# A mixer and mixture-of-experts block on one core: gathers and lists of the first expert units moved, one gate/up pair ahead of the first down product

## What was changed

- The load order is set by a new `load_no`: the first two gate/up loads of expert 1 come ahead of expert 0's four down loads, and TensorE multiplies that pair (`first_pair`) between unit 0's transposes and its down products.
- `next_gathers` spreads quad 1's eight gathers over the units as 0, 3, 3, 2 instead of 2, 2, 2, 2; from the third on, a unit's gathers follow its second down product. Later quads keep two to a unit.
- List 1 is made in unit 3 instead of unit 1 (`lists_in`).
- `tok_src` holds four float32r columns instead of two float32 ones: the token number and a zero, and the RMS factor as a rounded part and a rest. The list product runs on float32r, and `tensor_reduce` adds the two parts of each.

```diff
@@ -255,7 +255,7 @@
         gates = small("gates", [P, NT, NE])
         tok = small("tok", [P, 2, QUAD, 2])
         tok_x = small("tok_x", [P, 1, 2])
-        tok_src = small("tok_src", [P, NT, 2])
+        tok_src = small("tok_src", [P, NT, 4], F32R)
         stat = small("stat", [P, 96])
         halfb = small("halfb", [P, 2 * LB])
         sp = small("sp", [P, 8, LB])
@@ -346,11 +346,32 @@
                 return PAIRS * A + HID_PAIRS + HID_PAIRS // 2 + j - HID_PAIRS
             return PAIRS * A + HID_PAIRS + j + (0 if j < HID_PAIRS // 2 else FC)
 
-        LOADS = sorted((number(k, j), k, j) for k in range(NE) for j in range(PAIRS))
+        def load_no(k, j):
+
+            if k == 0 and j >= HID_PAIRS:
+                return number(k, j) + 2
+            if k == 1 and j < 2:
+                return HID_PAIRS + j
+            return number(k, j)
+
+        LOADS = sorted((load_no(k, j), k, j) for k in range(NE) for j in range(PAIRS))
+
+        def next_gathers(k):
+
+            g, u = k // QUAD, k % QUAD
+            if g + 1 == QUADS:
+                return (), ()
+            split = (0, 0, 3, 6, GROUPS) if g == 0 else (0, 2, 4, 6, GROUPS)
+            ns = tuple(range(GROUPS * (g + 1) + split[u], GROUPS * (g + 1) + split[u + 1]))
+            return ns[:2], ns[2:]
+
+        def lists_in(k):
+
+            return k // QUAD + 1 < QUADS and (k == QUAD - 1 or k % QUAD == 0 and k > 0)
 
         def used(k, count):
 
-            return number(k, count - 1) + 1
+            return load_no(k, count - 1) + 1
 
         def first(h):
             return isinstance(h, int) and h < 2
@@ -518,7 +539,7 @@
                 load_static(n)
             for b in range(2):
                 for f in range(FC):
-                    n = number(B, HID_PAIRS + f)
+                    n = load_no(B, HID_PAIRS + f)
                     if b == 0:
                         at_least(eng, S.pair_used, n - SLOTS + 1)
                     eng.dma_start(w_slot[n % SLOTS][:, :, b * F:(b + 1) * F],
@@ -578,8 +599,8 @@
                 step.done(eng.memset(bias[0:CHUNK, late:late + CHUNK], -1e30))
             step.mark(eng.memset(u_pad[:, 0:CONVW - 1], 0.0))
 
-            step.mark(eng.iota(tok_src[:, :, 0:1].rearrange("p t a -> p (t a)"), [[P, NT]], base=1,
-                               channel_multiplier=1, allow_small_or_imprecise_dtypes=True))
+            step.mark(eng.iota(stat[:, 64:64 + NT], [[P, NT]], base=1, channel_multiplier=1,
+                               allow_small_or_imprecise_dtypes=True))
             step.mark(eng.iota(tok_no[:, :], [[1, TX]], base=1, channel_multiplier=0,
                                allow_small_or_imprecise_dtypes=True))
 
@@ -861,9 +882,8 @@
                                 hidden_out(X, i, tok_x[:, 0, 1:2], i + 1, 2, 1)
                                 y_high(X, i)
                 hidden_out(S, k, tok[:, g % 2, u, 1:2], g + 1, 0, 2)
-                if g + 1 < QUADS:
-                    x_out(GROUPS * (g + 1) + 2 * u)
-                    x_out(GROUPS * (g + 1) + 2 * u + 1)
+                for n in sum(next_gathers(k), ()):
+                    x_out(n)
             y_high(S, A)
             hidden_out(S, B, tok[:, (QUADS - 1) % 2, QUAD - 1, 1:2], QUADS, 7, 2)
             for i in range(2):
@@ -1187,7 +1207,11 @@
                                      op1=ALU.mult).then_inc(members, 1)
             eng.wait_ge(members, 1)
 
-            eng.tensor_copy(tok_src[:, :, 1:2].rearrange("p t a -> p (t a)"), stat[:, HRS:HRS + NT]).then_inc(rstd_listed, 1)
+            rstd = stat[:, HRS:HRS + NT].unsqueeze(2)
+            step.mark(eng.tensor_copy(tok_src[:, :, 0:1], stat[:, 64:64 + NT].unsqueeze(2)))
+            step.mark(eng.memset(tok_src[:, :, 1:2].bitcast(F32), 0.0))
+            step.done(eng.tensor_copy(tok_src[:, :, 2:3], rstd))
+            eng.tensor_tensor(tok_src[:, :, 3:4], rstd, tok_src[:, :, 2:3].bitcast(F32), ALU.subtract).then_inc(rstd_listed, 1)
 
             eng.wait_ge(ranks_done, 1)
             rank = rt[:, 19, :, :]
@@ -1215,7 +1239,8 @@
 
                 eng.wait_ge(U.listed, g + 1)
                 n = tok_t.shape[1]
-                eng.tensor_copy(tok_t, ps[:, LIST_BANK, 0:2 * n].rearrange("p (u a) -> p u a", a=2)).then_inc(U.tok_ready, 1)
+                listed = ps[:, LIST_BANK, 0:4 * n].rearrange("p (u a b) -> p u a b", a=2, b=2)
+                eng.tensor_reduce(tok_t, listed, AX.X, ALU.add).then_inc(U.tok_ready, 1)
 
             def turn_back_list(U, k, g, tok_u):
 
@@ -1314,7 +1339,7 @@
             select_quad(1)
             for k in range(B):
                 g, u = k // QUAD, k % QUAD
-                if (k == 1 or u == 0 and k > 0) and g + 1 < QUADS:
+                if lists_in(k):
                     list_out(S, g + 1, tok[:, (g + 1) % 2, :, :])
                 if k > 0:
                     y_low(S, k - 1)
@@ -1656,8 +1681,8 @@
                     eng.wait_ge(S.sel_twice, NT * (g + 1))
                 for u in range(n):
                     for t in range(NT):
-                        ins = eng.matmul(ps[:, LIST_BANK, 2 * u:2 * u + 2],
-                                         sel_t[:, t, u, :, :].rearrange("p a s -> p (a s)").bitcast(F32),
+                        ins = eng.matmul(ps[:, LIST_BANK, 4 * u:4 * u + 4],
+                                         sel_t[:, t, u, :, :].rearrange("p a s -> p (a s)"),
                                          tok_src[:, t, :], start=(t == 0), stop=(t == NT - 1))
                 ins.then_inc(U.listed, 1)
 
@@ -1765,7 +1790,7 @@
                     gather(1)
                 elif u == 0:
                     eng.wait_ge(S.x_ready, KC * (g + 1))
-                for j in range(HID_PAIRS):
+                for j in range(2 if k == 1 else 0, HID_PAIRS):
                     if k == 0:
                         if j in (2, 4, 6):
                             gather(j)
@@ -1773,9 +1798,9 @@
                         if j == 6:
                             lists(S, 0, sel)
                         eng.wait_ge(S.x_ready, 2 * j + 2)
-                    if (k == 1 or u == 0 and k > 0) and g + 1 < QUADS and j == 1:
+                    if lists_in(k) and j == 1:
                         lists(S, g + 1, sel)
-                    n = number(k, j - j % 2)
+                    n = load_no(k, j - j % 2)
                     if j % 2 == 0:
                         arrived(n)
                         arrived(n + 1)
@@ -1789,28 +1814,40 @@
                             eng.matmul(ps[:, (1, 7)[n % 2], :], ones[0:1, :], fgain_row[:, n * F:(n + 1) * F], start=True,
                                        stop=True).then_inc(fgain_spread, 1)
 
+            def first_pair(k):
+                n = load_no(k, 0)
+                arrived(n)
+                arrived(n + 1)
+                for j in range(2):
+                    hidden(S, lambda kc: x_at(0, kc, k), 0, j, (n % SLOTS, (n + 1) % SLOTS))
+
             def unit_down(k):
-                g, u = k // QUAD, k % QUAD
-                if g + 1 < QUADS:
-                    gather(GROUPS * (g + 1) + 2 * u)
+                early, late = next_gathers(k)
+                for n in early[:1]:
+                    gather(n)
                 turn(S, k, 2)
-                if g + 1 < QUADS:
-                    gather(GROUPS * (g + 1) + 2 * u + 1)
+                for n in early[1:]:
+                    gather(n)
+                if k == 0:
+                    first_pair(1)
                 eng.wait_ge(S.h_ready, k + 1)
                 for f in range(FC):
-                    n = number(k, HID_PAIRS + f)
+                    n = load_no(k, HID_PAIRS + f)
                     arrived(n)
                     down(S, f, n % SLOTS)
+                    if f == 1:
+                        for n in late:
+                            gather(n)
 
             def last_two():
                 unit_hidden(A)
                 eng.wait_ge(fgain_out, 4)
                 for j in range(HID_PAIRS):
-                    n = number(B, j - j % 2)
+                    n = load_no(B, j - j % 2)
                     if j == HID_PAIRS // 2:
                         eng.wait_ge(S.h_ready, A + 1)
                         for f in range(FC):
-                            m = number(A, HID_PAIRS + f)
+                            m = load_no(A, HID_PAIRS + f)
                             arrived(m)
                             down(S, f, m % SLOTS)
                     if j % 2 == 0:
```

## The computation

```python
def hier_moe(x, rg_w, rg_b, re_w, re_b, w_gate, w_up, w_down):
    lg_g = xt @ rg_w + rg_b                     # 4 groups, top 1
    lg_e = (xt @ re_w + re_b)                   # 4 experts in each, top 2 inside the group
    ...
    y = jnp.zeros_like(xt)
    for e in range(16):
        he = jax.nn.silu(xt @ w_gate[e]) * (xt @ w_up[e])      # 2048 -> 512
        y = y + gate[:, e:e + 1] * (he @ w_down[e])            # 512 -> 2048
    return y

    h = h + concat([lru_out, att_out]) @ w_out
    h = h + hier_moe(rmsnorm(h, norm2_g), ...)
    out = rmsnorm(h, final_norm_g)[:, 16:]
```

## Where the time went without the edit

| | before |
|---|---|
| time, median of 3 (lowest, highest) | 888.95 us (888.75, 890.22) |
| profiled execution: its own time | 888.56 us |
| profiled execution: span | 886.8 us |
| granted TensorE clock, mean | 0.986 |
| TensorE matmul busy | 841.4 us (95%) |
| VectorE / ScalarE busy | 401.1 us (45%) / 276.4 us (31%) |
| DMA over the span | 266.42 MB, mean 300 GB/s |

### Profiler output for the unedited kernel

One profiled execution on the slowest core, in us unless ns is written; L12 is line 12 of the kernel. 1 busy time (PEld: TensorE's weight loads), 2 busy tenths in 40 slices (PEclk: granted clock), 3 DMA queues, 4 the chain that ended last, 5 costly groups with the idle time before them and its releaser, 6 DMA issues.

```text
span 886.8 us, 12352 instructions
## 1 busy us (share of the span) xinstructions
PE 841.4 (95%) x4981; PEld 553.5 (62%) x4981; DVE 401.1 (45%) x602; ACT 276.4 (31%) x447; POOL 46.4 (5%) x81
## 2 busy tenths in 40 slices
PE   7999999999999999999999999999999998889973
PEld 7999999999999888886544344443443333323321
DVE  6855555567778755554123222232222312221135
ACT  5444444446787644423111011110111101001103
POOL 4000000001232200000000000000000000000000
PEclk8999999999999999999999999999999999999997
DMA  9555555566656389567999999999999999999972
GB/s 253 150 144 142 142 143 145 149 183 169 190 162 188 124 316 360 191 254 299 357 401 421 422 421 419 422 420 421 421 421 421 422 421 422 421 422 420 422 300 96
DMA packets 128815, 266.42 MB, mean 300 GB/s; under 512 B 9618, under 2 KB 93683, under 8 KB 104435
## 3 DMA queue, kind: packets, MB, share of 16 engines
q1 hardware_dynamic: 128594, 265.76, 80.1%
q10 hardware_dynamic: 178, 0.05, 0.0%
HBM read 263.69 MB, written 2.10 MB: 300 GB/s over the span
## 4 chain that ended last, share of the span: by engine, by line
PE 77%; DMA 17%; DVE 2%; ACT 1%; SPq 1%; issue 0%; POOL 0%; DVEq 0%; ACTq 0%
PE ps L1696 19%; DMA w_slot<-in_exp_w_up 16%; PE ps L1412 9%; PE ps L1413 9%; PE ps L1417 9%; PE ps L1713 8%; PE ps L1587 6%; PE ps L1723 3%; PE ps L1594 3%; PE ps L1669 2%; DMA raw<-in_w_in 1%; PE ps L1490 1%; PE ps L1840 1%; PE ps L1659 1%; SPq L478 1%; PE ps L1468 1%
## 5 line engine op out<-in xcount | busy, mean ns | idle before, releaser
L1696 PE MATMUL ps<-w_slot,x_t 128*64 128x512 f32 x1024 | 242.1, 603 | 12.9 <-DMA w_slot<-in_exp_w_up 12.9
L1412 PE MATMUL ps<-xt_hi,w_hi 128*128 128x272 f32 (+1 forms) x640 | 163.8, 290 | 2.1 <-DVE xt_lo L920 2.1
L1696 PEld LDWEIGHTS ps<-w_slot,x_t 128*64 128x64 f32 x1024 | 76.9, 136 | 138.6 <-issue 137.8
L1413 PE MATMUL ps<-xt_lo,w_hi 128*128 128x272 f32 (+1 forms) x640 | 160.3, 286 | 0.0
L1235 DVE SCALAR_TENSOR_TENSOR h_res<-ps,gates,h_res 128x1024 f32<-128x1024 f32 x64 | 82.1, 1284 | 152.4 <-PE ps L1723 152.4
L908 DVE TENSOR_TENSOR w_lo<-raw,w_hi 128x2048 fp32r<-128x2048 f32 x56 | 127.8, 2286 | 41.5 <-ACT w_hi L653 41.5
L653 ACT ACTIVATE w_hi<-raw 128x2048 fp32r<-128x2048 f32 x56 | 107.2, 1915 | 92.1 <-DMA raw<-in_w_in 51.9
L1412 PEld LDWEIGHTS ps<-xt_hi,w_hi 128*128 128x128 f32 x640 | 120.9, 189 | 5.6 <-issue 5.2
L1413 PEld LDWEIGHTS ps<-xt_lo,w_hi 128*128 128x128 f32 x640 | 120.8, 189 | 0.3
L1713 PE MATMUL ps<-w_slot,h_f 128*64 128x512 f32 x480 | 108.6, 604 | 8.1 <-DVE h_f L1244 8.1
L833 ACT ACTIVATE gu_sb<-ps,tok 128x512 f32<-128x512 f32 x16 | 11.0, 690 | 252.0 <-PE ps L1696 252.0
(11 more groups left out here) (244 smaller groups left out, 774.9 us busy)
## 6 DMA issues: line engine op xcount, KB each, us to landing
w_slot<-in_exp_w_gate SPq DMA_DIRECT2D x64, 1024.0 KB, 22.6
w_slot<-in_exp_w_up SPq DMA_DIRECT2D x64, 1024.0 KB, 24.1
w_slot<-in_exp_w_down SPq DMA_DIRECT2D x60, 1024.0 KB, 22.2
raw<-in_w_in SPq DMA_DIRECT2D x40, 1024.0 KB, 5.7
raw<-in_w_out SPq DMA_DIRECT2D x16, 1024.0 KB, 5.0
w_slot<-in_exp_w_down SPq DMA_DIRECT2D x8, 512.0 KB, 16.3
h_res<-in_x SPq DMA_DIRECT2D x2, 1024.0 KB, 6.3
out<-yout SPq DMA_DIRECT2D x4, 512.0 KB, 4.5
```

The source lines that it names most:

```text
L1412: eng.matmul(o, w_hi[s][:, k, :], act_hi[:, k, t0:], start=(k == 0), stop=False, skip_group_check=True)
L1413: eng.matmul(o, w_hi[s][:, k, :], act_lo[:, k, t0:], start=False, stop=False, skip_group_check=True)
L1696: ins = eng.matmul(ps[side * C:(side + 1) * C, bank, :], x(2 * j + c), w_slot[slots[side]][:, half, c * F:(c + 1) * F], start=(j + c == 0) ...
```

## Measured

The edit hardly moved the run time (-0.47%).

| | before | changed |
|---|---|---|
| median of 20 runs each | 889.12 us | 884.48 us |
| lowest, highest | 885.36, 893.81 | 882.37, 891.70 |
| ratio, 95% interval | | 0.9953 [0.9934, 0.9972] |
| profiled execution: own time, span | 888.56, 886.8 us | 885.22, 883.5 us |
| TensorE matmul busy in the span | 841.4 us | 840.2 us |

The ratio is the changed kernel's time over that of before. By it the change saves 4.2 us, with an interval from 2.5 to 5.9 us; the medians differ by 4.6 us. The first view is the same stretches as the earlier trace rows, now of the changed kernel (columns as there: the last three are granted clock, DMA share, GB/s).

What follows compares the result with a forecast made beforehand. The prediction took the weight stream, at 421 GB/s from 460 us on, to bound the kernel, so only its earlier losses counted: 888.95 - 0.9 - 1.4 = about 886.65 us. It predicted 886.7 us, range 885.6 to 888.3.

Steps and rivals of the forecast that it cites:

- the sum: Whole kernel: 888.95 us less 0.9 us for the first loss and 1.4 us for the second, about 886.65 us.
- its term for the second stretch: Weight stream from 430 to 460 us: 1.4 of the 2.0 us lost there were expected back.
- TensorE time saved after 460 us is worth nothing: From 460 us on the weight stream bounds the kernel at 421 GB/s; only smaller stream losses before it move the end.
- The rival: All four lists: TensorE's saved work counts wherever it lies, 0.9 us each, 3.6 us off; no chance given.
- The first list in one pass takes 0.9 us off the first loss: Unit 0, 424 to 430 us, 2.5 us lost: a shorter list frees the last gate/up slots 0.9 us earlier.
- 1.4 of the 2.0 us of the second loss come back: 430 to 460 us, at 393 GB/s: moved pair frees two slots early, second list no longer delays the next pair; 1.4 us.
- Without the gather the transposes wait openly, and the moved pair fills the wait for `h_f`: Unit 0: removing the 1.13 us gather exposes ScalarE's copy, winning little; the 3.63 us pair fills the wait for h.
- Two more loads in stock by 437 us: Pair frees two slots at about 430 us, four down slots follow by 437 us; two more loads stocked during 15 us.
- The later gathers delay slots before a backlog stands (the way to the other side): Units 1 and 2: three gathers, 1.13 us each, bring loss back around 450 to 460 us; 889.3 us; slower 0.06.
- The range: Whole kernel: 885.6 to 888.3 us around 886.7 us; faster by over 0.2% 0.58, within 0.2% 0.36, slower 0.06.

Runs made afterwards that it cites:

- the second session: On another chip, both kernels rerun unaltered beside 23 runs of before (888.16 us): changed 885.31 us, ratio 0.997; before 888.43 us, ratio 1.0004.

## Review

### Why the direction and the path were right, and the size and the credit were not

The cause of the measured gain is that the weight stream starves less between 424 and 460 us. It reached 421 GB/s in every trace after 460 us, so what it was behind by then it stayed behind, and a lead of 2.9 us of bytes at 460 us was still 2.9 us at 840 us. It lost 4.5 us before (247 GB/s from 424 to 430 us, 393 from 430 to 460 us), 1.8 us changed (311 and 418 GB/s). Two traces of either kernel agree within about 0.1 us. The last weights that TensorE stands waiting for landed at 847.2 and 845.5 us before and at 842.7 and 842.2 us changed. The time fell by 4.2 us (interval 2.5 to 5.9) in the first comparison and by 2.7 us (0.4 to 4.8) in the second; the two stretches give 2.7 us. The forecast was 886.7 us, 2.3 us saved, with a range from 885.6 to 888.3 us; the measured median of 884.48 us lies below it. The step that failed is the sum: its term for the second stretch was too small, and it had no terms for the spread of a load's parts and for the end behind the last landing.

- **TensorE time saved after 460 us is worth nothing: right up to the last landing.** With 5.4 us of work added to TensorE in units 4 and 8, its waits for weights fell from 9.1 to 4.9 us and the last awaited load landed at 842.5 us, as without it (842.7). Behind that landing TensorE sets the pace, and there the forecast had no term (see the range, below). The rival, that 0.9 us saved on each of four lists makes 3.6 us, falls with the one-pass lists alone too: 887.96 us beside 887.98 us before, ratio 0.9998 [0.9976, 1.0019]. The Trainium skill, page "DMA: Bandwidth & Descriptors", section "Where 436 GB/s comes from", puts the ceiling of the 16 ports at 435 GB/s and says that for loads from HBM the memory's share of about 358 GB/s binds first; here, with one core at work, the trace stands at 421 in long stretches, near the first figure and above the second. No arrangement tried made the full stream faster than that.
- **The first list in one pass takes 0.9 us off the first loss: right.** The list took 0.79 us instead of 1.68, and the loss from 424 to 430 us fell from 2.5 to 1.6 us, with the one-pass lists alone to 1.5 us. (Only one pair of loads, two steps of 3.63 us together, stands behind that list, not two pairs.)
- **1.4 of the 2.0 us of the second loss come back: this step was mis-sized.** 1.8 us came back, and the sum of losses saved was 2.7 us where 2.3 were forecast. The credit was also misplaced. I gave it to the pair of expert 1 multiplied ahead of expert 0's down products, and to the second list taken out of its way. But with the lists in one pass and nothing else the second loss was already 0.6 us, and 2.4 of the 2.7 us of the two losses were saved: the second list, shorter by 0.9 us, stood ahead of most of unit 1's steps, just where stock was short. With everything but the pair, 2.2 us were saved, so the pair adds 0.5. With everything but the moved gathers and list, 1.8 us: the pair in front delays the down slots of unit 0, and only with the gathers and list 1 moved as well did it gain. The parts overlap and can't be added. This credit is read from the stream; the times don't bear it out. With the lists alone the ratio to before was 0.9998 (2.1 us faster to 1.7 us slower), and with everything but the pair 1.0 (1.8 us either way), so that neither interval holds its 2.4 or 2.2 us. With everything but the moved gathers and list it was 0.9983 (3.4 us faster to 0.3 us slower), which holds its 1.8 us.
- **Without the gather the transposes wait openly, and the moved pair fills the wait for `h_f`: right.** TensorE stood 0.8 us for ScalarE's copy and not at all for `h_f` in unit 0. Two more loads in stock by 437 us came true too: eight loads were issued between 424 and 437 us instead of six.
- **The later gathers delay slots before a backlog stands (the way to the other side): it didn't happen.** The rate from 430 to 460 us was 418 to 420 GB/s. A new wait of 0.7 us for `y_lo` in unit 1 appeared on TensorE instead, with stock at hand.
- **The range: too narrow.** It held what the two losses could do and nothing for what runs of one kernel do by themselves. Before ran between 885.4 and 893.8 us, the changed kernel between 882.4 and 891.7 us. Two missing terms are seen in the traces. In the first pair the last awaited load came 4.6 us earlier, of which 2.9 us are bytes and 1.7 us go with the parts of a load lying 3.5 instead of 5.5 us apart; in the second pair it came 3.3 us earlier, with 2.8 us from the two stretches and the parts 3.2 instead of 4.1 us apart. The other term has the opposite sign and came both times: in the last 40 us 24 matmuls of the last unit took 6.69 and 6.86 us instead of 5.37, in the first trace at a mean granted clock of 0.83 over 8 us, and the end behind the last landing took 40.8 and 41.0 us instead of 39.6 and 39.2. So the profiled spans differ by 3.3 and 1.5 us. The Trainium skill, same page, section "Why a DMA increments its semaphore by 16 and not by 1", says that the engines of one transfer finish independently and only the full count means that all data has landed; the trace agrees, with 3.2 to 5.5 us between the first and last part.

What stays open: why the first comparison gave 4.2 us and the second 2.7 us. The intervals overlap, and 2.7 us lies in both, so chance is enough. Open too is why the clock is lower in the last unit: the same 24 matmuls took 6.69 to 8.37 us in all five traces of kernels with the gathers or the pair placed otherwise, and 5.37 us in the two of before and in the one with the lists alone. With everything but the pair this slower end (41.0 us) takes back most of the 2.2 us that the stream gained; why the kernel with the lists alone, without a slower end, measured no faster than before is open. That early feeding also keeps the parts of the loads together (4.0 to 5.5 us apart at the end in the four traces without the pair in front, 3.2 to 3.7 us in the four with it) is possible and not shown.

The times of the variants resolve little by themselves: runs of before alone scatter over 7 us. In 31 runs of before, time and mean clock go together with a correlation of -0.75, about 6 us for 0.01 of clock. Read off a straight line through each kernel's runs at a clock of 0.985, before stands at 888.8 us, the one-pass lists alone at 886.9, everything but the pair at 886.3, everything but the moved gathers and list at 886.3, and the changed kernel with the late lists made four times over at 885.3; in the second session before stands at 889.3 and the changed kernel at 885.8. So every variant stands below before, as its smaller loss says, though the three partial ones don't follow the order of their losses (2.0, 2.3 and 2.7 us). This is a reading, not a proof, since the clock can itself depend on what the kernel does.

### What to carry to other kernels

Where a prefetch ring feeds a stream that is full from some point on, count the bytes that it is short of its full rate before that point; that loss, not the busy share of the compute engine, is what can come off the end. Two traces of a kernel gave it within about 0.1 us here, where the times scattered by several. Price the end behind the last landing apart: here it took back 1.2 and 1.8 us in the two pairs of traces. Put work that frees no slot (lists, gathers) where loads are in stock, and work that frees slots where they are not. When several such moves feed the same loss, price them together: after the first, little is left for the others.

### What was not expected of the hardware

- The 16 parts of one 1 MB load don't stay together. Around 460 us, when the stream fills, they land 0.5 to 3.3 us apart in the eight traces, at the end 3.2 to 5.5 us. The distance grows in single steps, not evenly: in the first trace of before from 1.6 us around 440 us to 3.3 us around 460 us, then 4.0 us at 560 us and 5.5 us from 760 us on, at an unchanged 421 GB/s. A consumer waits for the last part, so this costs time that the mean rate doesn't show.
- With few loads issued and not yet landed (3.3 on the mean from 430 to 460 us before, 7.9 from 470 to 650 us), a DMA share near full goes with less data: 393 GB/s at a share of 0.99 from 430 to 460 us before, 421 GB/s at 1.01 later. The busy share hid 2.0 us of loss that the GB/s column shows.
- The same 24 matmuls in the last unit, unchanged, took 5.37 us in both traces of before and with the one-pass lists alone, 6.69 and 6.86 us in the changed kernel, and up to 8.37 us in its variants, where the granted clock was lower. Beside the kernel with the one-pass lists alone, three of the four slower kernels differ only in the order of work of the first four units, over 300 us earlier.
